# Summing the adaptive norm's strips over partitions by VectorE's 32x32 turns and two groups of matmuls

**Trace summary.** How to read it: one execution, slowest core, us unless ns; L and a number is a source line. 1 busy time by engine, 2 the same in 40 slices (tenths; PEclk the granted TensorE clock), 3 DMA queues, 4 the chain that set the end, 5 groups by cost and what they waited for, 6 DMA issues and landing times.

```text
span 1520.1 us, 22036 instructions
## 1 busy us (share of the span) xinstructions
PE 1467.2 (97%) x8808; PEld 1242.2 (82%) x8808; DVE 788.6 (52%) x1498; ACT 670.2 (44%) x1105; POOL 556.8 (37%) x488
## 2 busy tenths in 40 slices
PE   6999999999999999999999999999998999999997
PEld 5888898888887888888788898777787887888876
DVE  2868458177386423560277411777713636555533
ACT  6334243333433242123452131777722536777752
POOL 2534233234334365435443233333442142231241
PEclk9999999999999999999999999999999999999999
DMA  6533314223322135532321110021011130100111
GB/s 223 179 113 112 111 58 155 94 79 116 84 75 65 56 127 178 176 129 97 111 83 56 56 65 28 21 77 22 12 57 49 53 80 18 19 14 5 56 56 56
DMA packets 134918, 122.48 MB, mean 81 GB/s; under 512 B 17844, under 2 KB 130624, under 8 KB 134816
## 3 DMA queue, kind: packets, MB, share of 16 engines
q1 hardware_dynamic: 134702, 121.04, 25.4%
q10 hardware_dynamic: 114, 0.03, 0.0%
HBM read 116.60 MB, written 2.10 MB: 78 GB/s over the span
## 4 chain that ended last, share of the span: by engine, by line
PE 82%; DVE 12%; ACT 2%; issue 2%; POOL 0%; SPq 0%; DMA 0%; DVEq 0%; ACTq 0%
PE ps L2214 10%; PE ps L2216 10%; PE ps L2215 10%; PE ps L2716 3%; PE ps L2275 3%; PE ps L2705 3%; PE ps L2435 3%; PE ps L2434 3%; PE ps L2538 3%; PE ps L2436 3%; PE ps L2303 2%; DVE q_two L1512 2%; PE ps L2206 2%; PE ps L2529 2%; PE ps L2207 2%
## 5 line engine op out<-in xcount | busy, mean ns | idle before, releaser
L1267 POOL TENSOR_TENSOR w_lo<-raw,w_hi 128x512 fp32r<-128x512 f32 x320 | 422.5, 1351 | 648.3 <-ACT w_hi L748 633.2
L2214 PE MATMUL ps<-h_hi,w_hi 128*128 128x512 f32 x632 | 253.6, 401 | 8.0 <-DVE u_g L1713 4.5
L2215 PE MATMUL ps<-h_lo,w_hi 128*128 128x512 f32 x632 | 247.6, 392 | 0.0
L2216 PE MATMUL ps<-h_hi,w_lo 128*128 128x512 f32 x632 | 247.6, 392 | 0.0
L748 ACT ACTIVATE w_hi<-raw 128x2048 fp32r<-128x2048 f32 (+1 forms) x77 | 145.5, 1890 | 126.4 <-PE ps L2216 52.3
L2214 PEld LDWEIGHTS ps<-h_hi,w_hi 128*128 128x128 f32 x632 | 119.7, 189 | 36.9 <-issue 12.0
L2216 PEld LDWEIGHTS ps<-h_hi,w_lo 128*128 128x128 f32 x632 | 119.5, 189 | 25.8
L2215 PEld LDWEIGHTS ps<-h_lo,w_hi 128*128 128x128 f32 x632 | 119.9, 190 | 23.6 <-issue 0.2
L2100 DVE CUSTOM_DVE_ANT_0 prob_b<-ps,no_mask 128x768 f32<-128x768 f32 x64 | 61.3, 958 | 38.0 <-PE ps L2695 36.9
L2206 PE MATMUL ps<-w_hi,h_hi 128*128 128x256 f32 x256 | 73.6, 287 | 0.0
L2207 PE MATMUL ps<-w_lo,h_hi 128*128 128x256 f32 x256 | 72.4, 283 | 0.0
(11 more groups left out here) (460 smaller groups left out, 3524.0 us busy)
## 6 DMA issues: line engine op xcount, KB each, us to landing
raw<-in_w_in_dram SPq DMA_DIRECT2D x32, 1024.0 KB
raw<-in_ada_w_dram SPq DMA_DIRECT2D x12, 1024.0 KB
raw<-in_a_w_in_dram SPq DMA_DIRECT2D x10, 1024.0 KB
raw<-in_w_in_dram SPq DMA_DIRECT2D x16, 512.0 KB
ada_strip<-in_ada_w_dram SPq DMA_DIRECT2D x7, 1024.0 KB, 6.6
ada_half<-in_ada_w_dram SPq DMA_DIRECT2D x10, 512.0 KB, 3.6
raw<-in_b_w_in_dram SPq DMA_DIRECT2D x5, 1024.0 KB
raw<-in_w_proj_a_dram SPq DMA_DIRECT2D x4, 1024.0 KB
```

What stands on the lines that cost most here:

```text
L1267: last = nc.gpsimd.tensor_tensor(w_lo[:, ph.w(s), p], raw[:, s % 2, p], w_hi[:, ph.w(s), p].bitcast(F32), ALU.subtract)
L2214: mm(ps[:, j, :], wh[:, k, c], xh[:, k, :], start=(k == 0), stop=False)
L2215: mm(ps[:, j, :], wh[:, k, c], xl[:, k, :], start=False, stop=False)
L2216: last = mm(ps[:, j, :], wl[:, k, c], xh[:, k, :], start=False, stop=(k == KT - 1))
```

**Old kernel.**

| what | value |
|---|---|
| time, median of 3 runs (lowest to highest) | 1522.52 us (1522.37 to 1525.46) |
| profiled execution: its own time | 1521.91 us |
| its span | 1520.1 us |
| TensorE (PE) busy | 1467.2 us, 97% |
| VectorE (DVE) busy | 788.6 us, 52% |
| ScalarE (ACT) busy | 670.2 us, 44% |
| GpSimd (POOL) busy | 556.8 us, 37% |
| granted clock of TensorE, mean | 0.989 |
| 560 to 700 us (merge stage): TensorE, VectorE busy | 140.0, 59.5 of 140 us |
| TensorE's waits for VectorE before 720 us: u_g | 5.1 us |
| the same: q_two, tot_a, v_tok | 0.9, 1.3, 1.6 us, each of 0.1 to 0.6 us |

**Reference program.**

```python
def modulate(x, g, shift, scale):
    return rmsnorm(x, g) * (1 + scale) + shift
...
def second_block(x, c, ctx, c_ctx, ...):
    for i in range(DEPTH_2):                      # two layers
        shift, scale, gate = jnp.split(jax.nn.silu(c) @ ada_w + ada_b, 3, axis=-1)
        shift_c, scale_c, gate_c = jnp.split(jax.nn.silu(c_ctx) @ ada_w + ada_b, 3, axis=-1)
        h = modulate(x, g_norm, shift[:, None], scale[:, None])
        hc = modulate(ctx, g_norm, shift_c, scale_c)
        ...                                       # attention mixer of the layer
        x = x + gate[:, None] * y
...
def reference(x, ...):
    x = first_block(x, ...)      # 512 x 1024: projections, gated linear attention, spatial gating, merge
    return second_block(x, c_2, ctx_2, c_ctx_2, ...)
```

**Modification.** VectorE keeps the last slice's result in bank 6, turns the whole bank in 32x32 squares into bank 7, and sums each square's 32 columns, which leaves 16 columns a strip (`ada_t[0]`, `ada_t[2]`). For a strip that TensorE multiplied, VectorE turns the 256 columns into SBUF and keeps columns 0 and 1 of each square (`ada_t[1]`). What is left to sum, over the four groups of 32 partitions, is done by TensorE for many strips at once: eight matmuls after strip 16, four after strip 23 (`ada_fold`), each with a 32-column `pick` as the stationary operand. VectorE copies the two results into `ada`. The sums and copies of each strip on TensorE and ScalarE are gone.

```diff
--- before.py
+++ after.py
@@ -33,17 +33,16 @@
 
 GATE_SLOT = (0, 1, None, 2, 3, None, 4, 5, None, 6, 7, None, 8, 9, 10, 11)
 
-HEAD_ADA, HEAD_SUM = {(1, 1): 3, (2, 0): 4, (5, 0): 7, (6, 0): 8}, {(2, 0): 3, (2, 1): 4, (5, 1): 7, (6, 1): 8}
+HEAD_ADA, HEAD_TURN = {(1, 1): 3, (2, 0): 4, (5, 0): 7, (6, 0): 8}, {(2, 0): 3, (2, 1): 4, (5, 1): 7, (6, 1): 8}
 
 
 
 N_FIRST, N_HEAD, N_ADA = 5, 17, 24
 FIRST_ADA = {2: (0,), 3: (1,), 4: (2,), 5: (3,), 6: (4,), 7: (5,), 8: (6,), 9: (7,), 10: (8, 9)}
-FIRST_SUM = {(0, 5): 0, (0, 7): 1, (0, 9): 2, (0, 10): 3, (1, 0): 4}
 FIRST_LOAD = {(0, 2): (0, 1), (0, 6): (2, 3), (0, 9): (4, 5), (1, 0): (6, 7), (1, 1): (8, 9)}
 MERGE_ADA = {(0, 6): 34, (0, 7): 35, (1, 1): 36, (1, 2): 37, (1, 3): 38, (1, 4): 39, (1, 5): 40, (1, 6): 41, (2, 1): 42,
              (2, 2): 43, (2, 3): 44, (2, 4): 45, (2, 5): 46, (2, 6): 47}
-MERGE_SUM = {(1, 1): 17, (1, 4): 18, (1, 6): 19, (2, 0): 20, (2, 4): 21, (2, 6): 22, (3, 0): 23}
+MERGE_FOLD = {(0, 4): 0, (3, 1): 1}
 MERGE_LOAD = {(1, 0): 17, (1, 1): 18, (1, 2): 19, (2, 0): 20, (2, 1): 21, (2, 2): 22, (3, 0): 23}
 OUT_STRIPS = ("o", "o")
 
@@ -312,7 +311,8 @@
         f_inv = at("f_inv", [P, 3, NT], F32, r_lb + 320)
         lb_floor = at("lb_floor", [P, 2, HEADS], F32, region(64))
         lb_rest = at("lb_rest", [P, 2, HEADS], F32, region(64))
-        ada = at("ada", [P, 96], F32, region(384))
+        r_ada = region(384)
+        ada = at("ada", [P, 96], F32, r_ada)
         c_sig = at("c_sig", [P, 2, KT], F32, region(64))
         r_gms = region(64)
         g_ms = at("g_ms", [P, 2, 2 * NT], F32, r_gms)
@@ -320,16 +320,13 @@
         c_raw = cols("c_2").tensor[:, ROW["c_2"][0]:ROW["c_2"][0] + 16].rearrange("p (o k) -> p o k", o=2)
 
         cT = at("cT", [P, 2 * KT + 32], F32, region(192))
-        ada_sb = [at(f"ada_sb{n}", [P, STRIP], F32, b) for n, b in enumerate((r_s + 10 * KB,))]
+        ada_turned = at("ada_turned", [P, STRIP], F32, r_s + 10 * KB)
         ada_half_w = [at(f"ada_half{n}", [P, KT // 2, STRIP], F32, b) for n, b in enumerate((r_s + 4 * KB, r_yb + 8 * KB))]
         ada_strip_w = at("ada_strip", [P, 2, 2048], F32, r_y)
-        ada_acc = [at(f"ada_acc{n}", [P, 2, STRIP], F32, r_s + b * KB) for n, b in enumerate((10, 16))]
-
-        def ada_mid(ph, it, s):
-
-            return ada_sb[0]
-
-        pick2 = at("pick2", [P, 2], F32, region(32))
+        ada_t = [at("ada_t0", [P, N_FIRST, 16], F32, r_ada),
+                 at("ada_t1", [P, N_HEAD - N_FIRST, 16], F32, r_s + 4 * KB),
+                 at("ada_t2", [P, N_ADA - N_HEAD, 16], F32, r_s + 16 * KB)]
+        pick = at("pick", [P, 32], F32, r_s + 18 * KB)
         v_stat = at("v_stat", [P, NT, 2], F32, r_mv)
         v_rstd = at("v_rstd", [P, NT], F32, r_mv + 32)
         ln_rows = at("ln_rows", [P, P], F32, r_tmp + 512)
@@ -348,8 +345,8 @@
         s_proj = sem("s_proj")
 
         s_ada = sem("s_ada")
-        s_adasb = sem("s_adasb")
-        s_adasum = sem("s_adasum")
+        s_adatn = sem("s_adatn")
+        s_adafold = sem("s_adafold")
         s_adaev = sem("s_adaev")
         s_czero = sem("s_czero")
         s_free = sem("s_free")
@@ -525,6 +522,10 @@
 
 
 
+        def evacuated(n):
+
+            return n + 2 * (n >= N_HEAD)
+
         def ada_count(n):
 
             return 16 * min(n + 1, N_FIRST) + max(0, min(n + 1, N_HEAD) - N_FIRST) + 16 * max(0, n + 1 - N_HEAD)
@@ -655,6 +656,7 @@
 
             sp.wait_ge(s_yb, GCH)
             sp.wait_ge(s_mix, GCH)
+            sp.wait_ge(s_adafold, 1)
             sp.dma_start(x_again[:, :, :], t["x"][0, :, :].rearrange("(n p) d -> p n d", p=P)).then_inc(s_x2, 16)
             for it in range(1, merge.iters):
                 merge_it(it)
@@ -784,14 +786,6 @@
                 act.wait_ge(s_lbx, 1)
                 nc.scalar.activation(lb_exp[:, :, :], lb_raw[:, :, :], ACT.Exp).then_inc(s_lbx, 1)
 
-            def ada_part(ph, it, s, bank):
-                act.wait_ge(s_ada, ada_count(ph.a(it, s)))
-                nc.scalar.activation(ada_mid(ph, it, s)[:, :], ps[:, bank, 0:STRIP], ACT.Copy).then_inc(s_adasb, 1)
-
-            def ada_out(n, bank):
-                act.wait_ge(s_adasum, n + 1)
-                nc.scalar.activation(ada[:, 4 * n:4 * n + 4], ps[:, bank, STRIP:STRIP + 4], ACT.Copy).then_inc(s_adaev, 1)
-
             def head_tiles(it, first):
                 sig = 13 * it
                 for s, kind in enumerate(HEAD_STRIPS):
@@ -828,16 +822,10 @@
                             nc.scalar.activation(a, bank, ACT.Sigmoid).then_inc(s_sig, 1)
                         if not first and kind != "v":
                             gla_keys(it - 1, tt)
-                        if (it, tt) in FIRST_SUM:
-                            ada_out(FIRST_SUM[it, tt], 7)
                         if first and tt == 3:
                             act.wait_ge(s_wsum, 1)
                             nc.scalar.activation(ws_sum[:, :, :].rearrange("p g s -> p (g s)"), ps[:, 4:6, :].rearrange("p a s -> p (a s)"),
                                                  ACT.Copy).then_inc(s_wsum, 1)
-                        if not first and (s, j) in HEAD_SUM:
-                            ada_out(heads.a(it, HEAD_SUM[s, j]), 6 + heads.j(HEAD_SUM[s, j]) % 2)
-                        if not first and (s, j) in HEAD_ADA:
-                            ada_part(heads, it, HEAD_ADA[s, j], 6 + heads.j(HEAD_ADA[s, j]) % 2)
                     if first and s == 0:
                         set_up()
 
@@ -941,8 +929,6 @@
                             act.wait_ge(s_proj, merge.t(it, s) + j + 1)
                             act.wait_ge(s_free, merge.t(it, s) + j - 1)
                             nc.scalar.activation(tmp[:, 2 * x + j, :], ps[:, j, :], ACT.Sigmoid).then_inc(s_sigm, 1)
-                        if (it, 2 * s + j) in MERGE_SUM:
-                            ada_out(MERGE_SUM[it, 2 * s + j], 7)
             for it in range(0, merge.iters):
                 merge_act(it)
 
@@ -1475,8 +1461,6 @@
                 dve.wait_ge(s_czero, 1)
                 v.tensor_tensor(cT[:, 0:2 * KT].rearrange("p (k o) -> p o k", o=2), c_raw, c_sig[:, :, :],
                                 ALU.mult).then_inc(s_setup, 1)
-                pairs = ident[:, :].rearrange("p (q r) -> p r q", r=32)[:, 0:2, :]
-                v.tensor_reduce(pick2[:, :], pairs, AX.X, ALU.add).then_inc(s_setup, 1)
                 base["n"] = chain["n"]
 
             base = {}
@@ -1569,18 +1553,16 @@
                 n, half = i // 2, i % 2
                 if n < N_FIRST:
                     dve.wait_ge(s_aw[half], 16 * (n + 2))
-                    w, acc = ada_half_w[half], ada_acc[0]
+                    w = ada_half_w[half]
                 else:
                     dve.wait_ge(s_aw[n % 2], 16 * (N_FIRST + (n - N_HEAD) // 2 + 2))
-                    w, acc = k_of(ada_strip_w, n % 2)[:, half * KT // 2:(half + 1) * KT // 2, :], ada_acc[1]
+                    w = k_of(ada_strip_w, n % 2)[:, half * KT // 2:(half + 1) * KT // 2, :]
                 if i == 0:
                     dve.wait_ge(s_setup, 2)
-                if i == 2 * N_HEAD:
-                    dve.wait_ge(s_adaev, n)
+                if n and not half:
+                    dve.wait_ge(s_adatn, n)
                 for x in range(KT // 2):
                     k = half * KT // 2 + x
-                    if k == KT - 1 and n:
-                        dve.wait_ge(s_adasum, n)
                     for o in range(2):
                         part, c = ps[:, 6, o * STRIP:(o + 1) * STRIP], cT[:, 2 * k + o:2 * k + o + 1]
                         if n or k:
@@ -1588,8 +1570,32 @@
                         if k == 0:
                             v.tensor_scalar(part, w[:, x, :], c, None, ALU.mult).then_inc(s_ada, 1)
                         else:
-                            v.scalar_tensor_tensor(part if k < KT - 1 else acc[:, o, :], w[:, x, :], c, part,
-                                                   ALU.mult, ALU.add).then_inc(s_ada, 1)
+                            v.scalar_tensor_tensor(part, w[:, x, :], c, part, ALU.mult, ALU.add).then_inc(s_ada, 1)
+                if half:
+                    dve.wait_ge(s_ada, ada_count(n))
+                    if n:
+                        dve.wait_ge(s_adaev, evacuated(n))
+                    v.transpose(ps[:, 7, :], ps[:, 6, :]).then_inc(s_adatn, 1)
+                    dve.wait_ge(s_adatn, n + 1)
+                    t_of, x = (ada_t[0], n) if n < N_FIRST else (ada_t[2], n - N_HEAD)
+                    v.tensor_reduce(t_of[:, x, :], ps[:, 7, :].rearrange("p (b r) -> p b r", r=32), AX.X, ALU.add).then_inc(s_adaev, 1)
+
+            def ada_turn(a, bank):
+                dve.wait_ge(s_ada, ada_count(a))
+                dve.wait_ge(s_adaev, a)
+                v.transpose(ada_turned[:, :], ps[:, bank, 0:STRIP]).then_inc(s_adatn, 1)
+                dve.wait_ge(s_adatn, a + 1)
+                v.tensor_copy(ada_t[1][:, a - N_FIRST, :].rearrange("p (b o) -> p b o", o=2),
```

(67 more changed lines are left out.)

**Outcome.** The edit hardly moved the run time (-0.48%).

The changed kernel took 1517.64 us (median of 7 executions, 1512.29 to 1519.02), the kernel before beside it 1522.52 us (median of 7, 1521.41 to 1526.99). The ratio is 0.9952, with a 95% interval of 0.9934 to 0.9971, so about 7.3 us are saved. The ratio is that of the means (1516.16 and 1523.42 us); the medians lie 4.9 us apart, since the changed kernel's executions spread more widely. The profiled execution of the changed kernel was its shortest, 1512.29 us, with a span of 1510.5 us at a mean granted clock of 0.989; the one of before has a span of 1520.1 us at the same clock. The two traces thus differ by 9.6 us, and the executions as a whole by less. Both numbers need an explanation.

A forecast was written before the change was run, and what follows sets the result against it. TensorE was taken to bound the kernel where the change acts: 16.2 us of sums removed, 2.9 us of products added, net 13.3 us less, about 1 us given back for waits. Predicted 1510 us, range 1505.5 to 1515.5.

The forecast's parts named there:

- sums over partitions: TensorE's one- and two-column records for 24 strips: 10.8 us for VectorE's twelve, 5.4 us for TensorE's twelve, 16.2 us removed.
- the new products: On TensorE, twelve products added, 24 records if in pairs, at about 0.12 us each: 2.9 us.
- 1 us of waits: Heads stage: VectorE's chain feeds TensorE within tenths of a microsecond (q_two, tot_a, v_tok), so about 1 us given back.
- my sum: 16.2 us removed from TensorE, 2.9 us added, net 13.3 us less, then about 1 us given back for waits.
- Sums beside a full TensorE: Strips VectorE multiplies: eight one-column records each, read in the merge stage at 0.90 us a sum, 10.8 us for twelve.
- Sums in the heads stage: Strips TensorE multiplies: four records each over pick2 push the next work back about 0.45 us, 5.4 us for twelve.
- nearly one for one: Where the change acts, TensorE is full, so work taken off its queue should shorten the kernel by nearly its length.
- VectorE's passes: Turn and reduction 1.4 us for twelve strips, turn and small copy 0.7 us for the others; 25 us, mostly hidden.
- the strongest way to the other side: VectorE's PSUM turns take two or three times the estimate; TensorE waits 24 us, near 1533 us; slower by over 0.2%: 0.03.

**Why the prediction was right in its direction and too large in its size.**

I forecast a saving of 12.5 us, to 1510 us, from 16.2 us of sums over partitions taken off TensorE, less 2.9 us for the new products and 1 us of waits. The kernel became faster, by the ratio 0.9952 (7.3 us, 1515.2 us from the 1522.52 us before, just inside the range to 1515.5 us; the changed kernel's own median of 1517.64 us lies above it). That it lies inside is partly luck: the new products cost 2.2 us less than in my sum, which made up for a part of what it had too small or left out.

**The main cause.** The time comes from the matmuls of one and two columns that left TensorE's queue. With all of that work put back and VectorE's new passes kept for the strips that it multiplies, the kernel took 1523.89 us beside 1524.35 us for the kernel before, a ratio of 0.9999. For these twelve strips ScalarE's copies stayed away in that run and gave nothing; VectorE's 26 us of new work cost about 1.2 us of the time, at one wait. The gain stayed below the forecast because the sums of the other twelve strips gave 1.9 us instead of 5.4, and because a load that now waits for the new products cost about 2.1 us.

**Sums beside a full TensorE: right.** For each strip that VectorE multiplies I read 0.90 us of TensorE for its sum of eight one-column records, 10.8 us for twelve. The lead of the changed trace grew by 6.4 us over the seven of the merge stage, and by about 4.3 us over the five of the first pass. Between these sums TensorE had no wait to fall into.

**Sums in the heads stage: this step failed.** Twelve strips are multiplied by TensorE between 98 and 411 us, in three passes over the heads' projections. For their sums the prediction said that work taken from TensorE's queue "should come off the end nearly one for one", and counted 5.4 us for twelve sums. With the old way for these twelve put back, the passes over the heads grew from 104.8 to 105.4 us each, 1.9 us for all three. The missing 3.5 us have two parts. The four sums of a pass pushed the next work back by 0.34, 0.12, 0.45 and 0.35 us, 3.8 us in all and not 5.4: I had taken the length read at one place for all. And 1.9 us of these is time that TensorE now waits for two results of VectorE: in each pass 0.88 us instead of 0.53 us for the tile v_tok, and 0.50 us instead of 0.22 us for tot_a. One such sum stood directly ahead of the wait for v_tok in the kernel before, so that taking it away only made the wait longer. A wait of half a microsecond behind a piece of work says that the piece is worth nothing until the wait's other side comes earlier. Two executions show the other side coming earlier: in the second pass VectorE had tot_a done 1.1 us sooner, the wait for it was gone, and the pass took 103.7 us instead of 104.7 us (the last section). The first profiled execution is one of the two, which is 1 us of luck in its 9.6 us.

**The new products: over-sized.** I took 0.12 us for each of the 24 records of the two groups of products, 2.9 us in all. With 32 columns in the stationary operand, 16 records took 0.36 us and 8 took 0.29 us, and both groups together set the next work back by 0.7 us.

**VectorE's passes: right in size, and the cost at another place.** VectorE turns a strip in 32x32 squares and reduces it, in 0.73 and 0.69 us, 1.42 us a strip where I had 1.4; in all it was busy for 26.0 us more where I had 25. I gave back 1 us for these passes in the heads stage. There they cost nothing: with the turns left out, TensorE's waits stayed at 0.88 and 0.50 us. The cost was 1.2 us in the first pass (a wait for the tile q_two at 98 us), where the last strip's passes stand ahead of the next pass's first work on VectorE; with all turns left out that wait was gone. The loss that I named as the strongest way to the other side didn't arise.

**Not in my sum: a load that waits for the new work.** x_again, a load of 2 MB, lands on one of the new tiles and so waits for the first group of products. It left 17.1 us behind the load ahead of it, and 0.5 us behind it in the kernel before, and the weights of the next merge pass stand behind it in the same queue. TensorE waited 1.86 us for them. With the products three tiles earlier the load left 0.5 us behind the one ahead of it, the wait was gone, the stretch from 412 us on to the use of x_again was 2.7 us shorter, and the kernel took 1512.26 us against 1517.12 us; part of that last difference is the clock of the executions (0.988 and 0.986). A further slip of 3 us of the same load made the wait 4.5 us in one kernel and 5.5 us in another. My sum had nothing for the new wait in the diff. The data is wanted only 150 us later; what counted was what stands behind it.

Together, for the two traces: 10.7 us gained beside a full TensorE and 2.9 in the heads stage (1.9 and the 1 us of luck), less 0.7 for the products, 1.2 for q_two and about 2.1 at x_again's stall, makes 9.6 us. That is the difference of the spans, whose mean clock is the same. The terms are read off the lead itself, so that they add up is no proof. What the other runs show by themselves is the 1.9 us of the heads stage, the wait for q_two, the stall behind x_again, and that the whole gain lies in TensorE's old work.

**Not in my sum: the clock.** The spans at a mean clock of 0.989 to 0.990 are 10 us apart, but the changed kernel's 14 executions had 0.986 on the mean and the kernel before 0.988. Over 1515 us, 0.002 is about 3 us of full clock, which is the size of what the mean lacks (7.3 us instead of 10). Apart from those behind a longer stall of x_again and in filling work, the falls lie behind TensorE's rests in code that both kernels share (near 455, 740, 780, 955, 1170 and 1275 us; rests of 1.5 to 3.8 us), and differ from one execution of the same kernel to the next (0.983 to 0.990 in the changed kernel). The Trainium skill ("TensorE: Matmul & The Clock Gate", what's actually happening) says that the throttled state is the default and that activity releases it, at half the rate or the full one. The places of the falls here agree with it. Why the changed kernel had more of the falls, by its change or by chance, isn't settled: two kernels delayed at 700 us were meant to tell, but the filling work brought the clock down itself. A late load can do it: with all of TensorE's old work back, the kernel with x_again 20.2 us late took 1536.76 us at clocks of 0.981 to 0.983, and the one with x_again early 1523.89 us at 0.985 to 0.990. But the twelve executions of the three kernels that have the early load and TensorE's work gone had 0.987 on the mean, hardly more than the 0.986 of the changed kernel, and no fall stands behind the 1.9 us stall in its two traces.

**What to carry to other kernels.**

Work taken off a busy engine pays by what stands behind it: in full beside a full queue (0.9 us a sum here), and not at all ahead of a wait. Before a new wait is put on a load, read which loads stand behind it in that queue, since the rest that this gives TensorE can cost clock on top of its length (12.9 us of time for a wait of 5.5 us in one pair of kernels here). A gain of half a per cent has to be compared at equal granted clock, and in more than one execution.

**What the runs showed of the hardware that was not expected.**

- One-column matmuls cost TensorE about 0.12 us a record with 128 stationary columns, those with 32 stationary columns about 0.02 to 0.04 us (0.36 us for 16 records, 0.29 us for 8). With 32 instructions of the first kind in a row TensorE is shown as busy for all of the 10 us that they last and for the 10 us behind them, and yet the granted clock is 0.59 and 0.73 in these two stretches, where the kernel without them has 1.00.
- The second pass over the heads took 103.7 us in the first trace of the changed kernel and 104.7 us in another execution of it. In the first, VectorE's sum over kb began 0.06 us ahead of GpSimd's subtraction and took 0.69 us:

```profile
237.28 0.69 DVE L1496 TENSOR_TENSOR kb<-kb,tot_b 128x512 f32<-128x512 f32 x1
```

```profile
237.34 6.47 POOL L1253 TENSOR_TENSOR w_lo<-raw,w_hi 128x512 fp32r<-128x512 f32 x4 [14.37 <-ACT w_hi L750]
```

In the second it began 0.17 us behind it and took 1.78 us:

```profile
236.73 1.78 DVE L1496 TENSOR_TENSOR kb<-kb,tot_b 128x512 f32<-128x512 f32 x1
```

```profile
236.56 6.50 POOL L1253 TENSOR_TENSOR w_lo<-raw,w_hi 128x512 fp32r<-128x512 f32 x4 [14.13 <-ACT w_hi L750]
```

VectorE then had its later result tot_a done 39.9 us into the pass in the first and 41.0 us in the second. So 0.2 us in the order of two engines were worth 1 us of the pass. It is not chance alone: in the five traces in which the sums of these strips are gone, the operation over kb took 1.78 us in 13 of the 15 passes, and 0.69 us in all twelve passes of the four traces that have the sums. Those four gain nothing by it, as one of the two operations that write tot_a then takes 1.32 us instead of 0.18 us, and tot_a is done at 41.1 us. The Trainium skill ("SBUF — State Buffer", SBUF: two separate sides) says that a VectorE operation with two SBUF inputs and a GpSimd operation that reads SBUF lock one pair of ports in turn, and that whichever starts first holds it for the whole instruction; the two traces agree.
